# The last tile's expert rows folded onto all 128 partitions

## What was changed

A new function `experts_folded` takes the place of `experts_alone`. The 64 sample rows are laid on 128 partitions twice, each copy with one half of the slots (64 gathers), and the 16 prompt rows eight times, each copy with 16 of the slots (16 gathers): 80 u gathers in place of 128. TensorE makes the folded indices, gates and token rows by products with parts of the identity; the folded token rows stay in PSUM, and the dots read them there. The first gather waits for the folded indices. The dots of the two parts are turned back into slots by tokens in two ways: two products for the halves, and a mask with one product for the groups. The start of the PSUM sums (`alpha` times the token rows) is issued at the beginning of the stage. The order of the v rows is changed: the two lanes of 32 sample rows alternate, then the 16 rows of the third lane follow, and the strips are filled for two or for four rows at a time. The closing layer norm and the stores, left out below, do what they did.

```diff
--- before.py
+++ after.py
@@ -783,6 +783,7 @@
 RING = 12
 BATCH = 4
 NSTRIP, STRIP = 2, 63
+FOLDS = SLOTS * PACK // P
 GELU = ((0, 112), (112, SLOTS))
 NW = 2
 LEVELS, LEVELS_PACK = 7, 4
@@ -2286,46 +2287,186 @@
             sp.wait_ge(self.S["y_out"], 16 * sum(len(self.outputs(tile)) for tile in self.y_tiles))
 
 
-def experts_alone(nc, e, pool_dma):
+def experts_folded(nc, e, pool_dma):
+
 
     ctx = ExitStack()
     with ctx:
-        S = Signals(nc, ctx, e.names, pool_dma)
-        e.begin(nc, ctx, S)
+        names = ["picked", "idx_taken", "spread", "masks", "dot", "act_done", "weight", "apart", "turned", "w_taken", "strip", "v_used",
+                 "ff_init", "gathered", "chain", "ff_read", "y_pre", "y_out"]
+        S = Signals(nc, ctx, names, pool_dma)
+        io, B, R = e.io, e.B, PACK
+        places = [(j, s) for s in range(32) for j in range(2)] + [(2, s) for s in range(TAIL)]
+        seq = [("u", n) for n in range(FOLDS)] + [("v", m) for m in range(R)]
+        strip_of = [m // 2 if m < SAMPLE else (SAMPLE + m) // 4 for m in range(R)]
+        firsts = [m for m in range(R) if m == 0 or strip_of[m] != strip_of[m - 1]]
         turn = [ctx.enter_context(nc.psum_tensor(f"turn{i}", [P, 512], F32, allow_name_mangling=True)) for i in range(2)]
+        spread = [ctx.enter_context(nc.psum_tensor(f"spread{i}", [P, D], F32, allow_name_mangling=True)) for i in range(2)]
+        part_of = [0 if n < SLOTS // 2 else 1 for n in range(FOLDS)]
+        cols = [slice(0, SLOTS // 2), slice(SLOTS // 2, FOLDS)]
+        dots, idxT, idx2 = e.dots, e.idxT[:, 0, :], e.idxT[:, 1, :]
+        picked, gates = turn[0][:, 0:FOLDS], turn[0][:, P:P + FOLDS]
+        of_group, of_token, apart = B["pick"][:, 0, 0:8], B["pick"][:, 0, 8:24], B["pick"][:, 1, :]
+        row = lambda g: e.ring[:, g % RING, :]
+
+        def landed(eng, g):
+            eng.wait_ge(S[f"in{g % RING}"], 16 * (g // RING + 1))
+
         with nc.Block() as block:
             @block.gpsimd
             def _(g):
-                at = e.pool(g)
-                e.pool_end(g)
+                g.wait_ge(S["idx_taken"], 1)
+                for i, (kind, n) in enumerate(seq):
+                    if i >= RING:
+                        was, m = seq[i - RING]
+                        if was == "u":
+                            g.wait_ge(S["dot"], m + 1)
+                        else:
+                            g.wait_ge(S["v_used"], m // BATCH + 1)
+                    if i == FOLDS:
+                        g.wait_ge(S["idx_taken"], 2)
+                    at = idx2[:, n:n + 1] if kind == "u" else idxT[:, 32 * places[n][0] + places[n][1]:32 * places[n][0] + places[n][1] + 1]
+                    g.indirect_dma_start(out=row(i), out_offset=None, in_=io["peer_u" if kind == "u" else "peer_v"][:, :],
+                                         in_offset=bass.IndirectOffsetOnAxis(ap=at, axis=0),
+                                         bounds_check=NEXP - 1, oob_is_err=False).then_inc(S[f"in{i % RING}"], 16)
+                for i in range(RING):
+                    g.wait_ge(S[f"in{i}"], 16 * len(range(i, len(seq), RING)))
+                g.sem_inc(S["gathered"], 1)
+                nums = [S[f"in{i}"].num for i in range(RING)]
+                g.dma_reset(range(min(nums), max(nums) + 1))
 
             @block.tensor
             def _(pe):
-                at = e.tensor(pe)
-                e.tensor_start(pe, turn[0])
-                at("rows")
-                e.tensor_turn(pe, turn[1])
-                e.tensor_end(pe)
+                ident, mm = B["ident"], nc.tensor.matmul
+
+                def fold(to, src):
+
+                    for b in range(2):
+                        mm(to[b * SAMPLE:(b + 1) * SAMPLE, 0:SLOTS // 2], ident[:, 0:SAMPLE], src[:, b * SLOTS // 2:(b + 1) * SLOTS // 2],
+                           start=True, stop=True, skip_group_check=True)
+                    for b in range(8):
+                        last = mm(to[b // 2 * 32:b // 2 * 32 + 32, SLOTS // 2:FOLDS], ident[SAMPLE:PACK, SAMPLE - b % 2 * TAIL:PACK + TAIL - b % 2 * TAIL],
+                                  src[SAMPLE:PACK, b * TAIL:(b + 1) * TAIL], start=(b % 2 == 0), stop=(b % 2 == 1), skip_group_check=True)
+                    return last
+
+                fold(picked, e.idx_f).then_inc(S["picked"], 1)
+                for b in range(2):
+                    for i in range(2):
+                        last = mm(spread[0][b * SAMPLE:(b + 1) * SAMPLE, i * 512:(i + 1) * 512], ident[:, 0:SAMPLE],
+                                  e.x[:, i * 512:(i + 1) * 512], start=True, stop=True, skip_group_check=True)
+                last.then_inc(S["spread"], 1)
+                nc.tensor.transpose(turn[1][:, 0:P], e.idx_f[:], ident[:, :]).then_inc(S["picked"], 1)
+                pe.wait_ge(S["idx_taken"], 1)
+                fold(gates, e.gate).then_inc(S["picked"], 1)
+                for i in range(2):
+                    for b in range(8):
+                        last = mm(spread[1][b // 2 * 32:b // 2 * 32 + 32, i * 512:(i + 1) * 512],
+                                  ident[SAMPLE:PACK, SAMPLE - b % 2 * TAIL:PACK + TAIL - b % 2 * TAIL],
+                                  e.x[SAMPLE:PACK, i * 512:(i + 1) * 512], start=(b % 2 == 0), stop=(b % 2 == 1), skip_group_check=True)
+                last.then_inc(S["spread"], 1)
+                for i in range(2):
+                    last = mm(e.ff[i][:, :], e.alpha[:], e.x[:, i * 512:(i + 1) * 512], start=True, stop=False, skip_group_check=True)
+                last.then_inc(S["ff_init"], 1)
+
+                pe.wait_ge(S["idx_taken"], 2)
+                pe.wait_ge(S["weight"], 1)
+                for b in range(2):
+                    last = mm(turn[1][b * SAMPLE:(b + 1) * SAMPLE, P:P + SAMPLE], dots[:, cols[0]], ident[:, b * SAMPLE:(b + 1) * SAMPLE],
+                              start=True, stop=True, skip_group_check=True)
+                last.then_inc(S["turned"], 1)
+                pe.wait_ge(S["apart"], 1)
+                mm(turn[0][:, 2 * P:2 * P + TAIL], apart, of_token, start=True, stop=True, skip_group_check=True).then_inc(S["turned"], 1)
+                for m in range(BATCH - 1, R, BATCH):
+                    some = range(m - BATCH + 1, m + 1)
+                    for t in some:
+                        landed(pe, FOLDS + t)
+                    pe.wait_ge(S["strip"], strip_of[m] + 1)
+                    for i in range(2):
+                        for t in some:
+                            j, s = places[t]
+                            at = j if t < SAMPLE else t % 4
+                            last = mm(e.ff[i][32 * j:32 * j + 32, :], e.strips[:, strip_of[t] % NSTRIP, at, 31 - s:63 - s],
+                                      row(FOLDS + t)[:, i * 512:(i + 1) * 512], start=False, stop=(s == 31), skip_group_check=True)
+                    last.then_inc(S["v_used"], 1)
 
             @block.scalar
             def _(act):
-                at = e.scalar(act)
-                at("rows")
-                e.scalar_turn(act, turn[1])
-                e.scalar_end(act)
+                for part in range(2):
+                    act.wait_ge(S["dot"], cols[part].stop)
+                    nc.scalar.activation(dots[:, cols[part]], dots[:, cols[part]], ACT.Gelu).then_inc(S["act_done"], 1)
+                    act.wait_ge(S["turned"], part + 1)
+                    if part == 0:
+                        nc.scalar.copy(e.wT[:, 0:SAMPLE], turn[1][:, P:P + SAMPLE]).then_inc(S["w_taken"], 1)
+                    else:
+                        nc.scalar.copy(e.wT[:, SAMPLE:PACK], turn[0][:, 2 * P:2 * P + TAIL]).then_inc(S["w_taken"], 1)
+                act.wait_ge(S["w_taken"], 2)
+                for m in firsts:
+                    (j, s), q = places[m], strip_of[m]
+                    width = strip_of.count(q)
+                    if q >= NSTRIP:
+
+                        act.wait_ge(S["v_used"], (firsts[q - NSTRIP + 1] - 1) // BATCH + 1)
+                    if m < SAMPLE:
+                        some = e.wT[:, :].rearrange("p (j m) -> p j m", m=32)[:, 0:2, s:s + 1]
+                    else:
+                        some = e.wT[:, SAMPLE + s:SAMPLE + s + 4].unsqueeze(2)
+                    nc.scalar.copy(e.strips[:, q % NSTRIP, 0:width, 31:32], some).then_inc(S["strip"], 1)
 
             @block.vector
             def _(v):
-                at = e.vector(v)
-                e.vector_mid(v)
-                e.vector_start(v, turn[0])
-                at("rows")
-                e.vector_turn(v)
-                e.vector_end(v)
+                c = Chain(v, S["chain"])
+                ident = B["ident"]
+                v.wait_ge(S["picked"], 1)
+                v.tensor_copy(idx2[:, 0:FOLDS], picked).then_inc(S["idx_taken"], 1)
+                v.wait_ge(S["picked"], 2)
+                v.tensor_copy(idxT, turn[1][:, 0:P]).then_inc(S["idx_taken"], 1)
```

(50 more changed lines are left out.)

## The computation

```python
def block(xb):                       # the tokens of a block, 1024 numbers each
    ...
    idx = i1 * N_KEYS + i2           # 8 heads x 16 choices = 128 slots for each token
    gate = jax.nn.softmax(cv, axis=-1)
    act = jax.nn.gelu(jnp.einsum('thkd,td->thk', u_tab[idx], xb).astype(jnp.float32), approximate=False)
    return jnp.einsum('thk,thkd->td', (gate * act).astype(xb.dtype), v_tab[idx])
...
hp = layer_norm(ALPHA * hp + ff[:n_p].reshape(hp.shape), ln2_g[l], ln2_b[l])
hs = layer_norm(ALPHA * hs + ff[n_p:].reshape(hs.shape), ln2_g[l], ln2_b[l])
```

## The kernel as it stood

| what | value |
|---|---|
| median of 3 runs | 5108.69 us (5092.82 to 5108.99) |
| profiled execution | 5086.77 us |
| its span in the profile | 5085.0 us |
| TensorE busy | 67% of the span |
| VectorE busy | 66% |
| GpSimd busy | 53% |
| u gathers in the whole kernel | 1152 |
| v gathers in the whole kernel | 1104 |

### Profiler output for the unedited kernel

One profiled execution on the slowest core, in us unless ns is written; L12 is line 12 of the kernel. 1 busy time (PEld: TensorE's weight loads), 2 busy tenths in 40 slices (PEclk: granted clock), 3 DMA queues, 4 the chain that ended last, 5 costly groups with the idle time before them and its releaser, 6 DMA issues. The chain is left out here.

```text
span 5085.0 us, 52741 instructions
## 1 busy us (share of the span) xinstructions
PE 3402.6 (67%) x17388; PEld 1931.7 (38%) x17388; DVE 3346.0 (66%) x7242; ACT 722.4 (14%) x2591; POOL 2707.1 (53%) x2288
## 2 busy tenths in 40 slices
PE   7978366599885666566499988476567546656206
PEld 5675352254551541442244464263244122211001
DVE  5335896598546896677587643697588757785480
ACT  2131210111310210210122121211111020000000
POOL 1000476466434675675365524576576666526675
PEclk9988678699897778778699989777877766578659
DMA  5453588799767899999799857889999986759768
GB/s 184 142 190 116 188 266 326 291 392 353 294 248 302 306 338 370 332 360 362 287 336 341 312 188 296 324 277 355 364 338 376 358 310 229 289 214 390 271 235 330
DMA packets 467261, 1497.45 MB, mean 294 GB/s; under 512 B 60096, under 2 KB 122240, under 8 KB 454416
## 3 DMA queue, kind: packets, MB, share of 16 engines
q0 software_dynamic: 324864, 1141.04, 60.7%
q1 hardware_dynamic: 120912, 330.45, 17.5%
q10 hardware_dynamic: 21216, 22.60, 1.4%
HBM read 1480.29 MB, written 55.52 MB: 302 GB/s over the span
## 5 line engine op out<-in xcount | busy, mean ns | idle before, releaser
L2094 POOL DMA_INDIRECT e_ring<-peer_u,e_idx x1152 | 1465.8, 1272 | 745.8 <-DVE e_dots L2130 333.8
L2094 POOL DMA_INDIRECT e_ring<-peer_v,e_idxT x1104 | 1194.5, 1082 | 865.8 <-PE e_ff L2246 452.7
L2130 DVE CUSTOM_DVE_ANT_0 e_ring<-e_ring,e_x 128x1024 f32<-128x1024 f32 (+1 forms) x1152 | 1382.3, 1230 | 337.2 <-DMA e_ring<-peer_u,e_idx 328.2
L2246 PE MATMUL e_ff<-e_ring,e_strips 128*32 128x512 f32 x4416 | 727.8, 758 | 547.5 <-DMA e_ring<-peer_v,e_idxT 492.3
L352 PE MATMUL p_ps<-p_hT,p_w 128*128 128x256 f32 (+2 forms) x1728 | 567.8, 483 | 0.0
L2246 PEld LDWEIGHTS e_ff<-e_ring,e_strips 128*32 128x32 f32 x4416 | 163.7, 126 | 1007.7 <-issue 1006.3
L352 PEld LDWEIGHTS p_ps<-p_hT,p_w 128*128 128x128 f32 x1728 | 327.7, 195 | 209.1 <-issue 130.2
L1129 POOL CAST hidden<-delta 128x128 bf16<-128x128 f32 (+1 forms) x9 | 2.8, 309 | 624.4 <-DMA delta<-hidden 604.4
L376 PE MATMUL p_ps<-p_w,p_hT 128*128 128x512 f32 (+1 forms) x576 | 249.8, 596 | 0.0
L1883 DVE MAX8 top<-kb_kdec 128x8 f32<-128x128 f32 (+1 forms) x144 | 40.2, 279 | 301.0 <-ACT kb_kdec L1606 301.0
L1259 PE MATMUL bank<-X,atp 128*128 128x128 f32 (+1 forms) x1120 | 171.1, 306 | 95.7 <-DVE XT L1687 82.3
(11 more groups left out here) (349 smaller groups left out, 4768.9 us busy)
## 6 DMA issues: line engine op xcount, KB each, us to landing
p_w<-w_in SPq DMA_DIRECT2D x156, 512.0 KB, 7.0
wbuf<-wc SPq DMA_DIRECT2D x56, 1024.0 KB, 8.0
wbuf<-w_out SPq DMA_DIRECT2D x40, 1024.0 KB, 10.3
e_ring<-peer_u,e_idx POOLq DMA_INDIRECT x1152, 6.5
e_ring<-peer_v,e_idxT POOLq DMA_INDIRECT x1104, 6.6
atp<-w_out SPq DMA_DIRECT2D x16, 1024.0 KB, 9.6
kb_kdec<-w_out SPq DMA_DIRECT2D x16, 1024.0 KB, 11.7
atp<-wc SPq DMA_DIRECT2D x16, 1024.0 KB, 8.1
```

What stands on the lines that cost most here:

```text
L2094: g.indirect_dma_start(out=self.ring[:, i % RING, :], out_offset=None, in_=table[:, :], in_offset=at, bounds_check=NEXP - 1, oob_is_err=Fa ...
L2130: v.tensor_tensor_reduce(out=self.ring[0:U, i, :], in0=self.ring[0:U, i, :], in1=self.x[0:U, :], scale=1.0, scalar=0.0, op0=ALU.mult, op1= ...
L2246: last = nc.tensor.matmul(self.ff[i][32 * j:32 * j + 32, :], self.strips[:, self.strip_of[t] % NSTRIP, j, 31 - s:63 - s], self.ring[:, sel ...
```

## On the chip

The kernel now needs 1.5% less time.

The changed kernel took 5026.79 us (median of 4 runs, 5025.64 to 5030.18) against 5108.84 us (5092.82 to 5114.65): a ratio of 0.9848, with a 95% interval of 0.9828 to 0.9869, or 82 us less.

What follows compares the result with a forecast made beforehand. The prediction took GpSimd and VectorE, with little room, to bound the last stage's u part, not the transfers. From a base near 5100 us, -67 + 4 + 3 - 2 + 9 = -53 us gave 5047 us, range 5022 to 5072 us.

Steps and rivals of the forecast that it cites:

- 48 steps fewer: Last stage's u part: 80 full gathers do the work, so 48 steps of 1.4 us leave the end's path, 67 us.
- The step that failed: U part's dots: one operand from PSUM may lengthen a dot to 1.3 to 1.5 us; 1.45 us a step, 4 us lost.
- The sign: Profile rows quoted for GpSimd: a u gather holds it 1.10 us, a full v gather 1.00 us.
- The old pace: Last stage's u part before: 35 gathers in 50 us, one per 1.4 us, expected hardly to change.
- The one lane: End of the v part: last 16 rows run one by one, 7.2 us a batch, four batches, some 9 us lost.
- The start and the turn: First gather waits for fold and copy, 3 us lost; sums' start leaves the u-to-v turn, net 2 us won.
- The predicted 53 us: Whole last stage: the terms -67 + 4 + 3 - 2 + 9 sum to -53 us.

## Afterwards

### Why the prediction was right in its direction and range, and 29 us too careful

The main cause: the last stage's u part is paced by GpSimd issuing gathers. The change does 80 of them in place of 128, and it also takes away a hold-up that made many of them longer. First to last u gather took 178.8 and 193.5 us in two traces of the kernel before and 102.2 us after. Two effects make that up, and runs separate them.

- **48 steps fewer.** Said: 48 steps of 1.4 us leave, 67 us, all on the end's path. The steps do leave, at 1.294 us each. With the token rows of the old kernel laid in PSUM and nothing folded, 128 gathers took 164.4 us from first to last, 1.294 us a step; folded, 80 took 102.2 us, again 1.294 us a step. The fold is worth 62 us, 48 x 1.294. That step is GpSimd's and not the transfers': it was the same with 80 rows a gather, at 254 GB/s and a DMA share of 0.70, as with 128 rows, at 409 GB/s and 1.03.
- **The step that failed: the PSUM operand counted as a cost.** Said: the pace hardly changes, and reading one operand of the dot from PSUM may lengthen the dot, 4 us lost at 1.45 us a step. The dot took 1.221 us for 1.225 us, so there was no cost, and it brought a gain that the prediction had no term for. While a dot with both operands in SBUF runs, a gather that begins inside it is held until the dot ends: with the token rows copied back to SBUF in the folded kernel, u gathers took up to 2.014 us, 1.162 us in the mean for 0.990 us, and the u part 13.9 us more. In the old kernel the change of operand alone brought the time from 5103.62 to 5070.44 us, 33 us (24 to 51 us by the 95% interval); the u part was 14.4 and 29.1 us shorter than in the two traces of that kernel unchanged. The Trainium skill, "SBUF — State Buffer", section "Who interferes with whom", says that a VectorE instruction with two SBUF inputs contends with a GpSimd instruction that reads SBUF, and that one with at most one does not outside the two-port modes. The traces agree: u gathers took up to 2.042 us beside SBUF dots, at most 0.999 us beside PSUM dots. The gathers take their indices from SBUF; that it is this read that waits is an argument, and no run isolates it.
- **The sign was in the rows.** The profile of the old kernel had a u gather at 1.103 us in the mean and a v gather, few of which meet a dot, at 0.997 us. The prediction quoted both and did not ask why the gather with fewer rows to move took longer.
- **The old pace was read from a quick execution.** The 1.4 us came from a profiled execution of 5086.77 us, below all of the kernel's other runs, with 36 of the 128 u gathers held. In a second trace, of 5118.31 us, 74 were held, the mean gather was 1.217 us and the step 1.52 us (193.5 us over 127 steps). The last stage of the change is 67 us shorter than in the first trace and 81 us shorter than in the second.
- **The one lane.** Said: the last 16 rows share a lane, run one by one, 7.2 us a batch, 9 us lost. The batch took 6.91 us; with the lanes mixed as before, the v part fell from 113.9 to 105.6 us, so 8.3 us were lost. The Trainium skill, "TensorEngine Tiling (Array Packing)", section "Key Properties", says that different tiles can run matmuls in parallel; the trace agrees, with 3.64 us for a batch over two lanes.
- **The start and the turn.** Said: 3 us lost at the start, and 2 us won at the turn from u to v, as the start of the sums leaves it. Measured: 1.3 us lost, and nothing won, 12.0 us from the last u gather to the first v product for 11.8 us. In both kernels TensorE stood idle just before that product until a v gather had landed, 1.18 us before the change and 2.65 us after, so moving the start of the sums ahead freed nothing.

Put together from the runs: 33 us for the operand, 62 us for the fold, less 8.3 us for the lane and 1.5 us for start and turn, is 85 us; 82 us were measured. The 33 us are the loosest term, so the sum agrees more closely than its terms allow to claim, and part of any difference of two times lies ahead of the last stage, which began 17.6 us apart in two traces of the same kernel. The predicted 53 us are 29 us below the measured, and the u part is where they are missing: the prediction gave it 63 us, the traces 77 and 91 us.

That the time lay in the range of 5022 to 5072 us was in part luck. The sum started from a base near 5100 us, and the median of the kernel before, measured beside the change, was 5108.84 us. From there the same sum gives 5056 us, and the measured 5026.79 us would lie 4 us below that range, moved with it.

### What to carry to other kernels

Where GpSimd's gathers set a stage's pace, look at the spread of their durations (minimum, median, longest) and not at the mean alone: here most took 0.99 us and some 2 us, and the long ones were held by a dot beside them. An operand of VectorE's work that stays the same for many instructions can be laid in PSUM when banks are free: here it cost the dot nothing (1.221 us for 1.225 us), and that alone took 33 us off the old kernel. The eight earlier tiles still read both operands of their dots from SBUF, and their 1,024 u gathers took 1.294 us in the mean in the first trace of before; whether the same step would shorten the time there, no run here shows. When work is folded or reordered, keep neighbouring small matmuls in different lanes to the end: here the last four batches, all in one lane, ran 27.64 us without a wait for a gather, and the one lane cost 8.3 us.

### What was not expected of the hardware

A held gather does not run slower, it waits: in the two traces of the old kernel and in the folded one with its dots back on SBUF, 38, 76 and 31 gathers, nearly all of them u gathers, took over 1.03 us; each began inside a dot, and each ended 0.85 to 0.88 us after that dot's end, wherever in the dot it had begun. How many are held differs between executions of an unchanged kernel: two of them differed by 31.5 us, 14.0 us of it in the last stage, with 38 held gathers in one and 76 in the other. The holds of that stage are not the whole scatter: five runs of the old kernel with its token rows in PSUM lay within 20 us and four of the change with its lanes mixed within 15 us, and in the traces of both no gather of the stage was held.
